# Gates and final norms by the MLP's six tiles, three of them between the groups of the next pair's up projection

### What is the reference?

```python
x = x + concat(a, b) @ w_out                 # mixers, not touched
f = relu(rms(x, g_mlp) @ w_up)               # 1024 -> 4096
x = x + (f * f) @ w_down                     # 4096 -> 1024
x = x + (p @ w_ple) * sigmoid(rms(x, g_ple) @ w_ple_gate)   # 256 -> 1024, 1024 -> 1024
y = rms(x, g_final)
```

### What does the change do?

Gates and final norms are cut by the MLP's six tiles. Those of tiles 0 and 1 stand between the up groups of pair 1, that of tile 2 between those of pair 2, one gate behind each up group from the 14th on. Tiles 3, 4 and 5 come after the last pair. The gate weights are loaded three times (in four pieces each), for pairs 1 and 2 into the upper ends of the four buffers of hidden activations, and at the end into the ring's place. The products of the norm (`HG`) go into buffers that the pair does not use at that time.

```diff
+NORMS: ... (0, 2), (1, 2), (0, 3), (1, 3), (2, 2), (3, 2), (2, 3), (4, 2), (5, 2), (3, 3), (4, 3)
+GATES_IN = ((), (0, 1), (2,))
+GATES_AT = 14
+LM = NM - 1
...
+    FH = [F_o[key] + 16 * MM for key in ((0, 0), (1, 0), (0, 1), (1, 1))]
+    WG = [[vbf(o, 2048)... for o in os_] for os_ in (FH, [win_o + 4096 * i for i in range(4)])]
-    HG = ... for o in (T_o, T_o + 6656, N_o, g.take(2 * KD * TM), g.take(2 * KD * TM))]
+    HG = ... for o in (N_o, SQ_o, N_o, T_o, T_o + 2 * KD * MM, N_o)]
...
 # TensorE
                 up(UPP * p + v)
-                if p == 2 and v in (22, 36, 50):
-                    total({22: 0, 36: 1, 50: 2}[v], 2)
+                if GATES_IN[p]:
+                    if v in (9, 13):
+                        total(2 * p - 2 + (v == 13), 2)
+                    g = v - GATES_AT
+                    if 0 <= g < 8 * len(GATES_IN[p]):
+                        gate(2 * p - 2 + g // 8, g % 8)
+                    if v in (38, 47)[:len(GATES_IN[p])]:
+                        m = 2 * p - 2 + (v == 47)
+                        total(m, 3)
...
-        for t in range(NT):
+        for m in (3, 4, 5):
             for d in range(KD):
-                gate(t, d)
-                if (t, d) == (0, 6):
-                    total(3, 2)
-                if (t, d) == (1, 4):
+                gate(m, d)
+                if (m, d) == (3, 5):
                     total(4, 2)
+                if (m, d) == (4, 3):
+                    total(5, 2)
...
 # VectorE
+                if GATES_IN[p]:
+                    m, two = 2 * p - 2, len(GATES_IN[p]) == 2
+                    if 11 <= u < 15 or (two and 17 <= u < 21):
+                        for k in range(2):
+                            gh(m + (u >= 17), 2 * (u - (17 if u >= 17 else 11)) + k)
+                    g = u - GATES_AT - 1
+                    if 0 <= g < 8 * len(GATES_IN[p]):
+                        g_prod(m + g // 8, g % 8)
+                    if 40 <= u < 44 or (two and 49 <= u < 53):
+                        for k in range(2):
+                            y(m + (u >= 49), 2 * (u - (49 if u >= 49 else 40)) + k)
...
+        adder(v, h, 4, 2, 0, 0)
+        adder(v, h, 4, 2, 1, 0)
+        for d in range(KD):
+            if d == 7:
+                gh(4, 0)
+                gh(4, 1)
+            g_prod(3, d)
+            if d in (4, 5):
+                adder(v, h, 5, 2, d - 4, 0)
+        for k in range(2, KD):
+            gh(4, k)
+        for d in range(KD):
+            if d >= 5:
+                for k in {5: (0, 1), 6: (2, 3, 4), 7: (5, 6, 7)}[d]:
+                    gh(5, k)
+            g_prod(4, d)
+        for d in range(KD):
+            y(3, d)
+            g_prod(5, d)
...
 # ScalarE
+                if GATES_IN[p]:
+                    m = 2 * p - 2
+                    if v in (0, 4):
+                        for half in range(2):
+                            squares(m + (v == 4), 2, half)
+                    if v in (10, 14):
+                        root(m + (v == 14), 2)
+                    g = v - GATES_AT - 1
+                    if 0 <= g < 8 * len(GATES_IN[p]):
+                        sigmoid(m + g // 8, g % 8)
+                    if v in (39, 48)[:len(GATES_IN[p])]:
+                        root(m + (v == 48), 3)
+                    if v in (31, 40)[:len(GATES_IN[p])]:
+                        for half in range(2):
+                            squares(m + (v == 40), 3, half)
...
-                if (t, d) == (0, 7):
-                    root(3, 2)
-                if (t, d) == (1, 7):
+                if (m, d) == (3, 6):
                     root(4, 2)
+                if (m, d) == (4, 4):
+                    root(5, 2)
...
 # GpSimd
-        load(28)
-        norm_adds(0, 2, *ALLP)
-        load(2)
-        norm_adds(1, 2, *ALLP)
-        load()
-        norm_adds(2, 2, *ALLP)
-        load(8)
+        load(7)
+        for p_ in range(1, PAIRS):
+            load(2)
+            load_gate(p_, 0)
+            load_gate(p_, 1)
+            load()
+            load_gate(p_, 2)
+            load_gate(p_, 3)
+            load()
+            norm_adds(2 * p_ - 2, 2, *ALLP)
+            norm_adds(2 * p_ - 1, 2, *ALLP)
+            load(2)
+            for m in GATES_IN[p_]:
+                for d in range(KD):
+                    g_add(m, d)
+                load()
+            if p_ == 1:
+                load_p(2)
+                load_p(3)
+            else:
+                load()
+            for m in GATES_IN[p_]:
+                norm_adds(m, 3, *ALLP)
+            load(8)
```

More of the change, by code:

```diff
@@ L62 @@
 NORMS = ((0, 0), (1, 0), (2, 0), (3, 0), (4, 0), (0, 1), (1, 1), (2, 1), (3, 1), (4, 1), (5, 1),
-         (0, 2), (1, 2), (2, 2), (3, 2), (4, 2), (0, 3), (1, 3), (2, 3), (3, 3))
+         (0, 2), (1, 2), (0, 3), (1, 3), (2, 2), (3, 2), (2, 3), (4, 2), (5, 2), (3, 3), (4, 3))
 NI = {tg: m for m, tg in enumerate(NORMS)}
-SECOND = {(4, 2), (1, 3), (3, 3)}
-BEFORE = {m: max(i for i in range(m) if (NORMS[i] in SECOND) == (tg in SECOND)) if tg not in ((0, 0), (4, 2)) else 0 for tg, m in NI.items()}
+SECOND = {(5, 2), (4, 3)}
+BEFORE = {m: max(i for i in range(m) if (NORMS[i] in SECOND) == (tg in SECOND)) if tg not in ((0, 0), (5, 2)) else 0 for tg, m in NI.items()}
+GATES_IN = ((), (0, 1), (2,))
+GATES_AT = 14
+LM = NM - 1
 UPS = [(p, c, h) for p in range(PAIRS) for ss in ([(0, 1), *((q,) for q in range(2, 8))] if p == 0 else [(q,) for q in range(8)])
@@ L125, in build_program @@
     xt = [din("xt%d" % t, (128, KD * (TS[t] if t else TW0))) for t in range(NT)]
-    ppt = [din("ppt%d" % t, (128, 2 * TS[t])) for t in range(NT)]
+    ppt = [din("ppt%d" % m, (128, 2 * MS[m])) for m in range(NM)]
     cstd = din("cst", (128, NCST))
@@ L202, in build_program @@
     wple = vbf(q.take(4096), 2048).rearrange("p (k n) -> p k n", k=2)
-    PT = [vbf(q.take(4 * TM), 2 * TM).rearrange("p (k n) -> p k n", k=2) for _ in range(2)]
+    PT = [vbf(q.take(4 * MM), 2 * MM).rearrange("p (k n) -> p k n", k=2) for _ in range(2)]
+    R3 = [vf32(q.take(MM * 4), MM) for _ in range(2)]
+    FH = [F_o[key] + 16 * MM for key in ((0, 0), (1, 0), (0, 1), (1, 1))]
+    WG = [[vbf(o, 2048).rearrange("p (c k n) -> p c k n", c=2, k=KD) for o in os_] for os_ in (FH, [win_o + 4096 * i for i in range(4)])]
+    TMG = [vf32(o + 4096, MM) for o in FH]
     def units(off, p):
@@ L216, in build_program @@
     g = Bump(U_o, U_o + 4 * BT)
-    HG = [vbf(o, KD * TM).rearrange("p (k n) -> p k n", k=KD) for o in (T_o, T_o + 6656, N_o, g.take(2 * KD * TM), g.take(2 * KD * TM))]
+    HG = [vbf(o, KD * MM).rearrange("p (k n) -> p k n", k=KD) for o in (N_o, SQ_o, N_o, T_o, T_o + 2 * KD * MM, N_o)]
     SQA = vf32(SQ_o, KD * TM)
@@ L220, in build_program @@
     SQB = vf32(g.take(KD * TM * 4), KD * TM)
[L221 to L225, removed]
+    TMG_LAST = [vf32(g.take(MM * 4), MM) for _ in range(6)]
     def xt_(t, full=False):
@@ L245, in scale_at, with hg @@
         if g == 2:
-            return RX if t == L else RT[t]
+            return RT[t % 4]
         return R3[t % 2]
+    def hg(m):
+        return HG[m][:, :, 0:MS[m]]
     def sq_at(t, g):
         return SQB if (t, g) in SECOND else SQA
-    cst_in, wpl_in, gate_in, ple_in = sem("cst_in"), sem("wpl_in"), sem("gate_in"), sem("ple_in")
+    cst_in, wpl_in, ple_in = sem("cst_in"), sem("wpl_in"), sem("ple_in")
+    gate_in = [sem("gate_in%d" % i) for i in range(4)]
     x0_in = [sem("x0_in%d" % i) for i in range(4)]
@@ L258, in build_program @@
     ring_in = [sem("ring_in%d" % i) for i in range(4)]
-    p_in = [sem("p_in%d" % t) for t in range(NT)]
+    p_in = [sem("p_in%d" % m) for m in range(NM)]
     stored = sem("stored")
@@ L411, in product, with embed, gate @@
             mm.then_inc(d_mm, 1)
-        def embed(t, d):
-            ps = bank(("e", t, d), [(x_ev if t == L and d >= 6 else g_mul, 8 * t + d + 1)])
+        def embed(m, d):
+            ps = bank(("e", m, d), [(x_ev if m == LM and d >= 6 else g_mul, 8 * m + d + 1)])
             pe.wait_ge(ple_in, 16)
-            pe.wait_ge(p_in[t], 16)
+            pe.wait_ge(p_in[m], 16)
             for k in range(2):
[L418 to L423, removed]
+                h.matmul(ps[:, 0:MS[m]], lhsT=wple[:, k, d * 128:(d + 1) * 128], rhs=PT[m % 2][:, k, 0:MS[m]], start=(k == 0), stop=(k == 1))
+        def gate(m, d):
+            embed(m, d)
+            ps = bank(("g", m, d), [(g_sig, 8 * m + d + 1)])
+            at = [p for p in range(PAIRS) if m in GATES_IN[p]]
+            pe.wait_ge(gate_in[d // 2], 16 * (at[0] if at else PAIRS))
+            w = WG[0 if at else 1][d // 2]
             for k in range(KD):
-                pe.wait_ge(gh_done, KD * t + k + 1)
-                m = h.matmul(ps[:, 0:TS[t]], lhsT=wgate[:, k, d * 128:(d + 1) * 128], rhs=HG[t][:, k, :], start=(k == 0), stop=(k == 7))
-            m.then_inc(g_mm, 1)
+                pe.wait_ge(gh_done, KD * m + k + 1)
```

(170 more changed lines are left out.)

99 lines of the change are left out of this document (43 added, 56 removed).

### Where does the old version spend its time?

How to read it: one execution, slowest core, us unless ns; L and a number is a source line. 1 busy time by engine, 2 the same in 40 slices (tenths; PEclk the granted TensorE clock), 3 DMA queues, 4 the chain that set the end, 5 groups by cost and what they waited for, 6 DMA issues and landing times.

```text
span 763.4 us, 13025 instructions; the slowest of 8 cores (759.8 to 763.4 us)
## 1 busy us (share of the span) xinstructions
PE 707.4 (93%) x4340; PEld 431.7 (57%) x4340; DVE 483.5 (63%) x814; ACT 260.6 (34%) x455; POOL 238.8 (31%) x251
## 2 busy tenths in 40 slices
PE   4799999999799998999999989999999999877893
PEld 2345555545466665666666656666666666433451
DVE  3776778868744459557444785564449657856855
ACT  3536625421325541000444300036641000645563
POOL 4538334550005410000000000014600000697983
PEclk9999999999999999999999999999999999988998
DMA  8996000035309853876666648766565666102235
GB/s 165 214 190 196 30 1 1 2 56 97 75 6 165 146 106 73 139 137 119 111 118 115 114 91 151 126 118 110 106 111 111 113 108 111 24 0 57 90 114 201
DMA packets 20145, 78.55 MB, mean 103 GB/s; under 512 B 1936, under 2 KB 12048, under 8 KB 13552
## 3 DMA queue, kind: packets, MB, share of 16 engines
q0 software_dynamic: 9888, 62.15, 45.9%
q1 hardware_dynamic: 10192, 15.57, 6.1%
HBM read 129.56 MB, written 8.59 MB: 181 GB/s over the span
## 4 chain that ended last, share of the span: by engine, by line
PE 75%; DVE 10%; issue 6%; POOL 4%; ACT 3%; DMA 1%; POOLq 0%; DVEq 0%; ACTq 0%; SPq 0%
PE ps L370 28%; PE ps L410 20%; PE ps L326 13%; PE ps L351 7%; DVE arena L680 3%; PE ps L426 3%; DVE arena L709 1%; DVE arena L727 1%; POOL arena L532 1%; PE ps L360 1%; POOL arena L1414 1%; DVE arena L720 1%; DVE arena L659 1%; DMA arena<-xt 1%; ACT arena L1110 1%
## 5 line engine op out<-in xcount | busy, mean ns | idle before, releaser
L370 PE MATMUL ps<-arena 128*128 128x344 bf16 (+1 forms) x1536 | 229.6, 312 | 2.4 <-DVE arena L652 2.4
L410 PE MATMUL ps<-arena 128*128 128x344 bf16 (+1 forms) x1344 | 198.9, 311 | 8.2 <-DVE arena L720 8.2
L370 PEld LDWEIGHTS ps<-arena 128*128 128x128 bf16 x1536 | 150.7, 98 | 81.5 <-issue 5.3
L1167 ACT ACTIVATE arena<-arena 128x344 bf16<-128x344 f32 (+1 forms) x192 | 92.6, 490 | 255.4 <-DVE arena L659 255.3
L410 PEld LDWEIGHTS ps<-arena 128*128 128x128 bf16 x1344 | 130.9, 98 | 75.7 <-issue 10.2
L659 DVE TENSOR_SCALAR arena<-ps 128x344 f32<-128x344 f32 (+1 forms) x192 | 99.2, 518 | 114.3 <-ACT arena L1167 85.8
L326 PE MATMUL ps<-arena 128*128 128x416 bf16 (+1 forms) x640 | 122.1, 341 | 6.0 <-DMA arena<-w_in 4.0
L532 POOL TENSOR_TENSOR arena<-arena 128x832 f32<-128x832 f32 (+5 forms) x70 | 101.8, 1469 | 31.6 <-ACT arena L1110 27.6
L326 PEld LDWEIGHTS ps<-arena 128*128 128x128 bf16 x640 | 62.2, 98 | 59.5 <-issue 10.3
L1110 ACT ACTIVATE arena<-arena 128x1664 f32<-128x1664 f32 (+2 forms) x38 | 56.7, 1512 | 87.6 <-DVE arena L720 64.9
L720 DVE TENSOR_TENSOR arena<-arena,ps 128x344 f32<-128x344 f32 (+1 forms) x84 | 43.2, 514 | 62.5 <-PE ps L410 62.0
(11 more groups left out here) (75 smaller groups left out, 491.6 us busy)
## 6 DMA issues: line engine op xcount, KB each, us to landing
arena<-w_up POOLq DMA_DIRECT2D x24, 1024.0 KB, 9.6
arena<-w_down POOLq DMA_DIRECT2D x24, 1024.0 KB, 9.4
yt<-arena SPq DMA_DIRECT2D x16, 416.0 KB, 2.6
arena<-xt SPq DMA_DIRECT2D x6, 832.0 KB, 8.1
arena<-w_in POOLq DMA_DIRECT2D x8, 512.0 KB, 19.7
arena<-w_out POOLq DMA_DIRECT2D x2, 1024.0 KB, 38.6
arena<-w_gate POOLq DMA_DIRECT2D x1, 2048.0 KB, 15.6
arena<-xt SPq DMA_DIRECT2D x4, 432.0 KB, 7.9
```

Of the source, the lines that this page charges most:

```text
L370: mm = h.matmul(ps[:, 0:MS[m]], lhsT=w[:, k, c % 4 * 128:c % 4 * 128 + 128], rhs=hm(m)[:, k, :], start=(k == 0), stop=(k == 7))
L410: mm = h.matmul(ps[:, 0:n], lhsT=w[:, k, :], rhs=f[:, k, :], start=(first and k == 0), stop=(k == 15), skip_group_check=not first)
L1167: h.activation(out=FB_(p, c % 2, half)[:, c // 2, :], in_=TMP[u % 6][:, 0:n], func=AF.Square).then_inc(f_done, 1)
```

### What were the times without the change?

| | before |
|---|---|
| median of 3 runs | 764.2 us (763.96 to 764.41) |
| profiled execution, its own time | 764.97 us |
| span of the slowest core, of all cores | 763.4 us, 759.8 to 763.4 us |
| TensorE matmul busy | 707.4 us (93%) |
| VectorE, ScalarE, GpSimd busy | 483.5, 260.6, 238.8 us |
| chain that ended last, by engine | PE 75%, DVE 10%, issue 6%, POOL 4%, ACT 3%, DMA 1% |
| squares of ScalarE (L1110), mean of one | 1512 ns |

### What happened to the run time?

Slower: a run takes 1.8% more time than it did.

| | before | after |
|---|---|---|
| ratio of the times, 95% interval | 1 | 1.0184 (1.0152 to 1.0216) |
| time | 764.3 us | about 778.4 us |
| profiled execution, its own time | 764.97 us | 779.72 us |
| span of the slowest core | 763.4 us | 778.2 us |
| spans of all cores | 759.8 to 763.4 us | 769.3 to 778.2 us |

A forecast was written before the change was run, and what follows sets the result against it. TensorE was taken to bound the up and down projections, but not the tail. 764 + 38 (added work) + 8 (pair waits) - 38 (tail) = 772 us, lowered to 769 us for a freer GpSimd; 80% between 757 and 780 us.

The forecast's parts named there:

- its largest saving: Tail after the last pair: 70 us where it was taken as 108.4 us, so 38 us less.
- The work added to the pairs: Up projections of pairs 1 and 2: three tiles of gates, 36 us, and four more sums of squares, about 2 us.
- The waits in the pairs: Start of pairs 1 and 2: TensorE reaches gate 14 before the norm's products are done; 4 us a pair, 8 us.
- The tail, 38 us less: Tail: 39 us of gates, waits of 8 and 6 us, 17 us of drain; 70 us where it was 108.4 us.
- The waits ahead of tiles 4 and 5: Tail: TensorE waits for each tile's root and eight gh, some 8 us before tile 4 and 6 us before tile 5.
- The deduction of 3 us: Short tail: GpSimd is freer and gh may be nearer 570 ns, so 769 us instead of 772 us.
- The case for faster: No wait in the pairs and only 6 us in the tail give about 756 us; faster by over 0.2%: 0.28.

### Why was the prediction right, and where its sizes were off?

The prediction said slower, 769 us where 778 us was measured, within its range of 757 to 780 us. Its reason, full price in the pairs and norm waits on top, is the one that the traces show; the size of its largest saving came out right by two errors that cancel.

**The main cause.** The change moves 35 us of gate matmuls from the tail into the up projections, where TensorE was already busy all the time, at the same price; the total of gate matmuls is the same. It could gain only by shedding idle time, and it shed none: TensorE's idle time in the tail stayed (26.5 us before, 26.2 us after), and the pairs gained 10.8 us of it. These 10.8 us are most of the 14.8 us by which the slowest core's span grew; 3.4 us are more busy time of TensorE (more of it at the lower clock, and the sums), and 1 us comes ahead of pair 1. The up projections grew by 52.05 us, of which TensorE idle is 10.8 us where it had been none, and the tail shrank by 38.2 us, of which 35 us are the matmuls (40 gates of 1.755 us before, 24 of 1.46 us after). The gates are counted here at their time at full clock. What the tail holds beside them went from 46.2 to 43.2 us, though the tail now has three tiles where it had five.

Moving the sums, roots and products of the pairs' norms later took 6.5 us off; forming the products of tiles 4 and 5 with tile 3's root, which leaves their own norms out, took 9.6 us off; both took 16.5 us off and ended 0.32% below the kernel before. So the loss is mostly the latency of norms that TensorE now waits for. In the pairs this is shown by the waits and by the edit that shortened them. In the tail the waits for `gh` rose from none to 11.0 us, while 8.8 us of waits for `root` and `g_prod` that stood there before went; the edit to the tail bounds what these waits cost, and does not show what another order with the norms in place would cost. The finer cut by itself made no measurable difference (ratio 1.0006).

**The work added to the pairs, 38 us.** Right in kind, and a little small: TensorE's busy time in the two up projections rose by 29.0 and 12.2 us, 41.3 us. The gates themselves are 35.5 us of that (16 of 1.49 and 8 of 1.46 us); seven sums where three stood, some of it at the lower clock (1.6 us on this core), are most of the rest.

**The waits in the pairs, 4 us a pair and 8 us in all.** This is the step that failed in size and in place. They were 7.6 and 3.2 us. The prediction put them all ahead of the first gate. It had `gh` done at 24 us and TensorE at the gate at 18.5 us; the last of the eight products ended 23.5 us into pair 1, but each matmul waits for its own product only, so the gate lost 1.0 us in each pair, and the second tile's sum of squares ahead of it 1.9 and 1.5 us. It did not list the final norms' sums: squares at group 31 or 40 and the sum seven groups later leave 8.2 us (7 x 1.17) for two squares and five adds, and TensorE waited 2.2 and 2.5 us in pair 1, and 0.7 us in pair 2. The second of these waits hangs on the first: in ScalarE's list the first tile's root, with a table load of 1.28 us, stands right ahead of the second tile's squares.

**The tail, 38 us less.** Right, at 38.2 us, but by luck. The prediction let the tail before begin at 655 us and so took it for 108.4 us, where it is 116.4 us from 647.0 us on. It summed the tail after to 70 us, where it is 78.2 us: the gates with their waits took 58.25 us instead of 53 us (39 and 14), the drain 19.95 us instead of 17 us. Both are short by about 8 us, and the difference hides it. The waits ahead of tiles 4 and 5, forecast at 8 and 6 us, were 7.7 and 3.3 us for `gh`, 11.0 us in all. The timeline ahead of the first gate of tile 4, slowest core:

```profile
716.28 0.31 PE L445 MATMUL ps<-arena 128*128 128x344 bf16 x1 [2.20 <-DVE arena L761]
717.42 0.31 PE L445 MATMUL ps<-arena 128*128 128x344 bf16 x1 [0.83 <-DVE arena L761]
718.57 0.31 PE L445 MATMUL ps<-arena 128*128 128x344 bf16 x1 [0.84 <-DVE arena L761]
...
720.92 0.44 PE L445 MATMUL ps<-arena 128*128 128x344 bf16 x1 [1.56 <-DVE arena L761]
722.06 0.45 PE L445 MATMUL ps<-arena 128*128 128x344 bf16 x1 [0.70 <-DVE arena L761]
```

Within each of the two runs a matmul comes 1.14 us after the one before, about the time of one `gh`, and takes 0.44 us instead of 0.31 us once the clock has fallen.

**The deduction of 3 us**, from 772 to 769 us, for a `gh` nearer 570 ns beside a freer GpSimd, failed outright. The groups of VectorE in the tail's gates:

```profile
L761 DVE SCALAR_TENSOR_TENSOR arena<-arena 128x344 bf16<-128x344 f32 x16 | 15.2, 1004 | 3.9 <-ACT arena L1164 3.9
L771 DVE SCALAR_TENSOR_TENSOR arena<-arena,ps 128x344 f32<-128x344 f32 x8 | 4.5, 562 | 0.0
```

`gh` (L761) took 1004 ns on average there; the median of all 48 in the kernel is 572 ns. Three that ran from 738.91 us, while GpSimd stood idle, took 1.54 us together; six that ran from 717.69 us, nearly all beside its adds, took 6.50 us. The `y` (L771) has the same operation and width, and stays at 562 ns in the same stretch; its second input is in PSUM where `gh` reads two inputs from SBUF. The Trainium skill, "GPSIMD Engine Reference", section "Specifications", says that GpSimd's SBUF interface is shared with VectorE and contends with VectorE's instructions of two SBUF inputs. The trace agrees: 1004 ns against 562 ns, with GpSimd busy for 41.5 of 58.25 us.

**The case for faster**, that both latencies hide and 756 us results, was approached only by leaving out the norms of tiles 4 and 5 and placing the pairs' sums later: 762.3 us, since VectorE's list at the start of pair 1's down projection (1.6 us) and GpSimd's list in the tail then hold TensorE instead.

Summed on the slowest core, the miss of 9 us is 6 us in the pairs (3.3 us of work, 2.8 us of waits), 3 us of deduction, and 1 us ahead of pair 1, less 0.6 us because the spans start from 763.4 us and the prediction from 764 us.

Part of it is that core's own: the middle of the eight cores lost 9.1 us, not 14.8 us. What stays open is how much of the tail's remaining 43 us a better order of GpSimd's list would free; that was not tried.

### What carries over to other kernels?

Work moved from a stage with idle time into a saturated one was paid in full there, so it gains only what idle time it takes away; count both stages' time beside the work itself, here 46.2 us before and 43.2 us after in the tail. A tile whose own norm stands between it and its matmuls needs another tile's matmuls ahead of it; the shorter tail has fewer of them, and TensorE's waits for `gh` there went from none to 11.0 us. When norms are threaded through a list of matmuls, work out for each sum the time from its squares to its addends, the final norms' too, and put the sum that many groups later: placing three of pair 1's sums two to four groups later, and its gates one later, took 7.0 us off its up projection here. Look at the other engines' lists too: 1.6 us came back in the down projection behind it, where VectorE's products now stood ahead of its sums. And take a stage's start from the line of its first instruction before you forecast its length.

### What did the runs show of the hardware?

The same wait had different sequels on different cores of one execution. Ahead of the first sum for a final norm in pair 1, core 7 waited 2.23 us and core 0 waited 2.22 us. Core 7's sum then took 1.51 us and its next 72 matmuls 11.60 us (above). Core 0:

```profile
432.70 0.83 PE L377 MATMUL ps<-arena 128*128 128x352 f32 x2 [2.22 <-POOL arena L578]
433.37 10.66 PE L387 MATMUL ps<-arena 128*128 128x344 bf16 x72
```

That is 1.6 us of difference from one wait: the sum ran near half speed, the 1.2 GHz level (granted clock 0.50 from 436.2 to 438.2 us), on core 7, and at 2.4 GHz (1.00 from 432.7 to 434.7 us) on core 0. Cores 1, 4 and 7 had this stage at 111.3 to 111.4 us, the other five at 109.7 us. With the sums placed later core 7 had it at 104.3 us, with a mean clock of 1.00 instead of 0.98, and the slowest of the eight at 105.1 us. The Trainium skill, "TensorE: Matmul & The Clock Gate", section "What's actually happening", says that a busy monitor gates TensorE's clock and that how many matmuls run slow varies from run to run; that the cores of one execution differ here fits this, though the page does not speak of cores.

The tail shows a like split. Its gates took 56.6 to 57.3 us on cores 0, 2, 5 and 6 and 58.3 to 58.8 us on the other four, its drain 18.5 us on the first four (granted clock 0.80) and 19.7 to 20.0 us on the others (0.64 to 0.72), for one program. Core 7 is on the slow side all three times and core 0 on the fast side, 4.7 us in all. In the kernel before all eight cores had the gates at 97.6 to 97.9 us, and with the roots of tiles 4 and 5 out of the way at 48.8 to 48.9 us.
